# Expert weights in one 32 KB run, result stores on the sync engine, four result buffers

### Which function is being tuned?

```python
def expert_block(args):
    xb, e = args
    hid = jax.nn.silu(xb @ w1[e]) * (xb @ w3[e])     # w1, w3: 1024 x 512
    return hid @ w2[e]                               # w2: 512 x 1024

y_slots = lax.map(expert_block, (x_slots, blk_eid)).reshape(n_blocks * MOE_BLOCK, D)
y_assign = y_slots[dest].astype(jnp.float32) * s_gate[:, None]
return jax.ops.segment_sum(y_assign, s_tok, num_segments=T).astype(x2.dtype)
```

### Which lines change?

The stores move from ACT's instruction stream to SP's, behind the loads that follow `down_done`. There are four buffers `yo` instead of two, with a semaphore each; the two new ones lie over memory that the router used. w1 and w3 of an expert are put side by side in DRAM (`moe_w13`) ahead of the launch, so that an expert's two 2 MB loads of 16 KB per partition become one 4 MB load of 32 KB per partition, into two neighbouring slots. A pair then has four loads instead of six.

```diff
-    m.yo = [sp(512) for _ in range(2)]
+    assert sp.at >= at + 1024
+    m.yo = [sp(512) for _ in range(2)] + [Space(arena, at + 512 * i)(512) for i in range(2)]
...
+    m.wpair = [Space(arena, first + 2 * KT * FF * i)(2 * KT * FF) for i in range(WSLOT // 2)]
...
-PARTS = ("w1", "w3", "w1", "w3", "w2", "w2")
+PARTS = {0: "w13", 2: "w13", 4: "w2", 5: "w2"}
...
 def load_expert(sp, m, G, A, at, i):
     pp, j = at // 6, at % 6
     e = 8 * i + 2 * pp + (j // 2 if j < 4 else j - 4)
-    sp.dma_start(m.w[at % WSLOT], expert_src(A, PARTS[j], e)).then_inc(G[f"e_in{at % WSLOT}"], 16)
+    dst = m.w[at % WSLOT] if j >= 4 else m.wpair[at % WSLOT // 2]
+    sp.dma_start(dst, expert_src(A, PARTS[j], e)).then_inc(G[f"e_in{at % WSLOT}"], 16)
...
     def loads(i, n):
         for x in range(n):
             pp, j = x // 6, x % 6
+            if (x + WSLOT) % 6 not in PARTS:
+                continue
             sp.wait_ge(G["up_done" if j < 4 else "down_done"], 4 * i + pp + 1)
             load_expert(sp, m, G, A, x + WSLOT, i)
+            if j == 4:
+                store(i, pp)
+
+    def store(i, pp):
+        sp.wait_ge(G["yo_ready"], 4 * i + pp + 3)
+        sp.dma_start(y_slots[bass.ds(8 * CAP * i + 2 * CAP * pp, 2 * CAP), :]
+                     .rearrange("r (h c) -> h r c", h=2), m.yo[pp]).then_inc(G[f"y_sent{pp}"], 16)
...
# act_moe
-            act.wait_ge(G["yo_ready"], 4 * i + pp + 3)
-            act.dma_start(y_slots[bass.ds(8 * CAP * i + 2 * CAP * pp, 2 * CAP), :]
-                          .rearrange("r (h c) -> h r c", h=2), m.yo[pr])\
-               .then_inc(G[f"y_sent{pr}"], 16)
...
# dve_moe
-                dve.wait_ge(G[f"y_sent{pr}"], 16 * g + 16)
-                dve.tensor_copy(m.yo[pr], banks[3 + pr][:, :]).then_inc(G["yo_ready"], 1)
+                dve.wait_ge(G[f"y_sent{2 * h + pr}"], 16 * i + 16)
+                dve.tensor_copy(m.yo[2 * h + pr], banks[3 + pr][:, :]).then_inc(G["yo_ready"], 1)
...
# host_layout
+    up = [a.pop(k)[0].reshape(NE, P, KT * FF) for k in ("moe_w1", "moe_w3")]
+    a["moe_w13"] = np.concatenate(up, axis=2)
```

More of the change, by code:

```diff
@@ L916 @@
 MOE_SEMS = ["up_done", "hs_ready", "hid_ready", "ht_turned", "ht_ready", "down_done", "yo_ready",
-            "y_sent0", "y_sent1", "g_ready", "gather_done", "xt_ready", "g_step",
+            "y_sent0", "y_sent1", "y_sent2", "y_sent3", "g_ready", "gather_done", "xt_ready", "g_step",
             "ov_in", "ov_g", "ov_gathered", "ov_xt", "ov_up", "ov_hs", "ov_hid", "ov_turned",
@@ L934, in moe_memory @@
     m.r1 = [sp(T) for _ in range(12)]
+    at = sp.at
     m.prod = sp(T, NG * GE)
@@ L950, in moe_memory @@
     m.ht = sp(FF // P, 2 * CAP)
-    m.yo = [sp(512) for _ in range(2)]
+    assert sp.at >= at + 1024
+    m.yo = [sp(512) for _ in range(2)] + [Space(arena, at + 512 * i)(512) for i in range(2)]
     at = sp.at
+    first = sp.at
     m.w = [sp(KT * FF) for _ in range(WSLOT)]
+    m.wpair = [Space(arena, first + 2 * KT * FF * i)(2 * KT * FF) for i in range(WSLOT // 2)]
     norm_views(m, m.norm_at)
@@ L956, in moe_memory @@
     return m
-PARTS = ("w1", "w3", "w1", "w3", "w2", "w2")
-NLOAD = 6 * NE // 2
+PARTS = {0: "w13", 2: "w13", 4: "w2", 5: "w2"}
 NGRP = NE // 4
@@ L973, in expert_src @@
 def expert_src(A, part, e):
-    k = FF // P if part == "w2" else KT
-    return A["moe_" + part][0][bass.ds(e, 1), :, :].rearrange("a (p k) n -> p (a k n)", k=k)
+    if part == "w2":
+        return A["moe_w2"][0][bass.ds(e, 1), :, :].rearrange("a (p k) n -> p (a k n)", k=FF // P)
+    return A["moe_w13"][bass.ds(e, 1), :, :].rearrange("a p n -> p (a n)")
 def load_expert(sp, m, G, A, at, i):
@@ L982, in load_expert, with expert_in @@
     e = 8 * i + 2 * pp + (j // 2 if j < 4 else j - 4)
-    sp.dma_start(m.w[at % WSLOT], expert_src(A, PARTS[j], e)).then_inc(G[f"e_in{at % WSLOT}"], 16)
+    dst = m.w[at % WSLOT] if j >= 4 else m.wpair[at % WSLOT // 2]
+    sp.dma_start(dst, expert_src(A, PARTS[j], e)).then_inc(G[f"e_in{at % WSLOT}"], 16)
+def expert_in(i, pp, j):
+    return 48 * i + 16 * ((6 * pp + j) // WSLOT) + 16 if j % 2 == 0 else 16 * i + 16
 def loads_of_router(sp, m, G, A):
@@ L998, in loads_of_router, with sp_moe @@
         load(dst, consts[:, cols[name][0]:cols[name][0] + cols[name][1]])
-    for at in range(WSLOT):
+    for at in (0, 2, 4, 5, 6):
         load_expert(sp, m, G, A, at, 0)
-def sp_moe(sp, m, G, A, eb_dram):
+def sp_moe(sp, m, G, A, eb_dram, y_slots):
+    for n in range(4):
+        sp.sem_inc(G[f"y_sent{n}"], 16)
     sp.wait_ge(G["routed"], 1)
@@ L1017, in sp_moe @@
     loads(NIT - 1, 24 - WSLOT)
+    store(NIT - 1, 2)
+    store(NIT - 1, 3)
+    for n in range(4):
+        sp.wait_ge(G[f"y_sent{n}"], 16 * NIT + 16)
     sp.wait_ge(G["eb_in"], 16)
@@ L1025, in sp_moe @@
             sp.wait_ge(G["ov_down"], j + 1)
-            sp.dma_start(m.w[0], expert_src(A, "w1", e)).then_inc(G["ov_in"], 16)
-            sp.dma_start(m.w[1], expert_src(A, "w3", e)).then_inc(G["ov_in"], 16)
+            sp.dma_start(m.wpair[0], expert_src(A, "w13", e)).then_inc(G["ov_in"], 16)
             sp.dma_start(m.w[4], expert_src(A, "w2", e)).then_inc(G["ov_in"], 16)
@@ L1060, in pair @@
         slots = [(6 * pp + j) % WSLOT for j in range(6)]
-        for j in range(4):
-            pe.wait_ge(G[f"e_in{slots[j]}"], 48 * i + 16 * ((6 * pp + j) // WSLOT) + 16)
+        for j in (0, 2):
+            pe.wait_ge(G[f"e_in{slots[j]}"], expert_in(i, pp, j))
         for k in range(KT):
@@ L1114, in pe_moe @@
             pe.wait_ge(G["ov_xt"], j + 1)
-            pe.wait_ge(G["ov_in"], 48 * j + 48)
+            pe.wait_ge(G["ov_in"], 32 * j + 32)
             for k in range(KT):
@@ L1139, in act_moe @@
     act.activation(m.r1[3], m.r1[2], ACT.Exp).then_inc(G["r_exp"], 1)
-    act.sem_inc(G["y_sent0"], 16)
-    act.sem_inc(G["y_sent1"], 16)
     act.sem_inc(G["ov_sent"], 16)
@@ L1169, in act_moe @@
     experts(NIT - 1, True)
-    act.wait_ge(G["y_sent0"], 16 * NGRP + 16)
-    act.wait_ge(G["y_sent1"], 16 * NGRP + 16)
+    for n in range(4):
+        act.wait_ge(G[f"y_sent{n}"], 16 * NIT + 16)
     act.wait_ge(G["routed"], 1)
@@ L1333, in dve_moe @@
         dve.wait_ge(G["gather_done"], 2 * NGRP)
-        dve.wait_ge(G["y_sent0"], 16 * NGRP + 16)
+        dve.wait_ge(G["y_sent0"], 16 * NIT + 16)
         dve.sem_inc(G["ov_step"], 1)
@@ L1356, in _ @@
         def _(sp):
-            sp_moe(sp, m, G, A, eb_dram)
+            sp_moe(sp, m, G, A, eb_dram, y_slots)
         @block.tensor
```

### Where does the old version spend its time?

How to read it: one execution, slowest core, us unless ns; L and a number is a source line. 1 busy time by engine, 2 the same in 40 slices (tenths; PEclk the granted TensorE clock), 3 DMA queues, 4 the chain that set the end, 5 groups by cost and what they waited for, 6 DMA issues and landing times. The chain is left out here.

```text
span 3669.6 us, 29297 instructions
## 1 busy us (share of the span) xinstructions
PE 2984.2 (81%) x12116; PEld 1559.9 (43%) x12116; DVE 673.6 (18%) x1777; ACT 489.9 (13%) x954; POOL 254.9 (7%) x247
## 2 busy tenths in 40 slices
PE   6999999999865455454455449999999999999999
PEld 4666666544642122122122126444444464444443
DVE  1222222210130000100100032332220123321102
ACT  1222232210010000000000021310000113110000
POOL 1000002210000000000000030020000110110000
PEclk9999999999977777787777679899999998999999
DMA  6211111112179998898889841112221211122220
GB/s 199 52 35 52 35 35 52 46 46 92 55 302 428 379 381 345 378 393 358 378 365 393 355 174 71 58 46 69 80 92 69 71 60 68 41 74 80 78 83 35
DMA packets 192664, 587.39 MB, mean 160 GB/s; under 512 B 16434, under 2 KB 142642, under 8 KB 167730
## 3 DMA queue, kind: packets, MB, share of 16 engines
q1 hardware_dynamic: 186210, 569.19, 40.3%
q10 hardware_dynamic: 4160, 8.39, 0.6%
q0 software_dynamic: 2192, 8.39, 0.6%
HBM read 571.26 MB, written 14.68 MB: 160 GB/s over the span
## 5 line engine op out<-in xcount | busy, mean ns | idle before, releaser
L2310 PE MATMUL bank<-arena 128*128 128x512 f32 (+2 forms) x1472 | 608.9, 576 | 9.1 <-DVE arena L1675 9.1
L1068 PE MATMUL bank<-arena 128*32 128x512 f32 x2048 | 264.5, 674 | 224.2 <-DMA arena<-in_moe_w 223.1
L330 PE MATMUL bank<-arena 128*128 128x384 f32 x1280 | 430.9, 489 | 14.3 <-DMA arena<-in_w_in 14.3
L2310 PEld LDWEIGHTS bank<-arena 128*128 128x128 f32 x1472 | 276.0, 191 | 340.1 <-issue 330.1
L330 PEld LDWEIGHTS bank<-arena 128*128 128x128 f32 x1280 | 237.4, 190 | 175.1 <-DMA arena<-in_w_in 14.5
L2319 PE MATMUL bank<-arena 128*128 128x512 f32 x704 | 303.2, 592 | 0.0
L1077 PE MATMUL bank<-arena 128*128 128x128 f32 x128 | 28.8, 366 | 280.6 <-DVE arena L1319 280.6
L1790 PE MATMUL bank<-arena 128*128 128x512 f32 (+3 forms) x736 | 250.2, 498 | 0.0
L1068 PEld LDWEIGHTS bank<-arena 128*32 128x32 f32 x2048 | 75.4, 122 | 411.0 <-issue 411.0
L2319 PEld LDWEIGHTS bank<-arena 128*128 128x128 f32 x704 | 133.1, 189 | 168.4 <-issue 168.4
L1790 PEld LDWEIGHTS bank<-arena 128*128 128x128 f32 x736 | 138.3, 190 | 101.2 <-issue 69.5
(11 more groups left out here) (299 smaller groups left out, 2571.7 us busy)
## 6 DMA issues: line engine op xcount, KB each, us to landing
arena<-in_moe_w SPq DMA_DIRECT2D x192, 2048.0 KB, 24.4
arena<-in_w_up SPq DMA_DIRECT2D x44, 1024.0 KB, 7.7
arena<-in_w_in SPq DMA_DIRECT2D x52, 512.0 KB, 5.7
arena<-in_w_down SPq DMA_DIRECT2D x10, 2048.0 KB, 7.7
arena<-in_w_in SPq DMA_DIRECT2D x12, 1024.0 KB, 5.2
y_slots<-arena ACTq DMA_DIRECT2D x32, 256.0 KB
arena<-in_w_in SPq DMA_DIRECT2D x4, 2048.0 KB, 9.5
arena<-in_w_out SPq DMA_DIRECT2D x4, 2048.0 KB, 8.2
```

Source lines behind the costliest of these rows:

```text
L330: ins = pe.matmul(banks[s % 2][:, 0:CW], m.aT[:, k, tile(t)], w[:, k, :], start=(k == 0), stop=(k == KT - 1))
L1068: ins = pe.matmul(banks[pr][q:q + CAP, :], m.xt[:, k, c:c + CAP], up_view(m, slots[2 * e2 + up])[:, k, :], start=(k == 0), stop=(k == KT - 1))
L2310: ins = pe.matmul(banks[2 * (j % 2) + half][:, part], w[:, k, c0:c0 + P], m.aT[:, k, part], start=(k == 0), stop=(k == KT - 1))
```

### How fast was the old version?

| what | value |
|---|---|
| median of 3 runs | 3670.3 us |
| the profiled execution: time, span | 3671.4 us, 3669.6 us |
| TensorE busy (whole span) | 2984.2 us, 81% |
| VectorE, ScalarE busy | 673.6 us, 489.9 us |
| granted TensorE clock, mean | 0.908 |
| expert loads (L983) | 192 of 2 MB, 24.4 us from issue to landing (median) |
| first and last up matmul (L1068) start | 1067.2 us, 2120.0 us |

### What happened to the run time?

The kernel needs nearly the same time, 0.25% more.

The changed kernel took 3681.9 us (median of 15 runs, 3679.62 to 3684.81) against 3672.8 us before (15 runs); the ratio is 1.0025, with a 95% interval of 1.0017 to 1.0032. The profiled execution has a span of 3678.1 us. What was forecast as 107 us less is 9 us more.

A forecast was written before the change was run, and what follows sets the result against it. The weight stream, interrupted by a chain through the result store, bounds the expert stage; running through at 428 GB/s saves 119 us, less some 12 for gaps, stores and tail: 107 us, so 3563 us, range 3543 to 3608 us.

The forecast's parts named there:

- The weight stream bounds the stage and doesn't run at its rate: Expert stage, about 1067 to 2125 us: weights carried 428 GB/s in one slice, a mean of 372.5 in the ten behind.
- What interrupts it is the chain: Expert stage: VectorE waits 753.4 us for stores, ACT sits behind its copy, TensorE waits 278.9 us, and loads stop.
- A store that lands late, behind loads in the same queue, then holds nobody: Result stores: ACT issues none and a buffer is written again four pairs later instead of two, so late landing delays nobody.
- TensorE's 20 us a pair fit under the stream: Expert pair: TensorE's own work spans about 20 us, while the pair's 12.6 MB need 29.4 us at 428 GB/s.
- The sum, 119 us at 428 GB/s less 12: Ten slices, 342 MB: 798 us instead of 917, 119 us less; some 12 off for gaps, stores and tail leaves 107.
- The 32 KB run counts as nothing: Weight loads: the longer run itself gains nothing, since 16 KB runs already reach the full rate.
- Slower only if the stream fell to 355 GB/s, 3715 us: Ten slices: 32 KB runs with stores in one queue take 963 us; slower by over 0.2% had chance 0.03.

### Why was the prediction wrong?

The main cause: two of the 16 DMA engines carry every result store, whose outermost dimension is the two halves of its columns, and these two set the pace of the expert stage before the change and after it. With each store issued as two stores of 64 rows, which spreads its packets over all engines, the changed kernel fell from 3681.9 to 3538.1 us, and the kernel before, with that edit alone, from 3673.3 to 3542.6 us. With every store issued twice the changed kernel rose to 3834.2 us (one run). The change left the shape of the store as it was, so it couldn't win.

- *The weight stream bounds the stage and doesn't run at its rate.* Right. It ran at about 373 GB/s over 800 us after the change, and at 430 GB/s with stores spread.
- *What interrupts it is the chain: copy waits for store, ACT waits for copy, TensorE waits for the SiLU, and with no slot free the stream runs dry.* This is the step that failed. The chain was there and the change did break it: the copy's wait of 753.4 us for stores is gone, and the turning matmuls wait 28.4 us instead of 278.9. But TensorE then waited 481.6 us for weights, a pair took 34.5 us and the rate stayed. The stream had not run dry for want of issued loads: in the dips of the kernel before and after, the mean busy share of the 16 engines is 0.13, and between 1100 and 2000 us at least two engines are active all the time, behind the others. I read a mean over 16 engines as one stream. The chain was a consequence: in the kernel before, a store's 64 packets on an engine took turns with 16 KB packets of weights, so its landing is estimated at 64 x (0.611 + 0.084) = 44 us, and copies waited up to 37.6 us for it. In the kernel before with stores spread, and nothing else changed, half a store landed in 8.1 us and no copy waited.
- *A store that lands late, behind loads in the same queue, then holds nobody.* Wrong. A store's 64 packets take 5.4 us on each of the two engines that carry it, and the loads wait for these two: the pair took 34.5 us, where the weights alone need 29.2 us on an engine.
- *TensorE's 20 us a pair fit under the stream.* Right: with spread stores a pair takes 29.85 us, and TensorE still waits 13.7 us for weights before the next one.
- *The sum, 119 us at 428 GB/s less 12.* The size of the prize was about right, a little low: the two kernels with spread stores are 131 and 135 us faster than the kernel before. The change didn't collect it.
- *The 32 KB run counts as nothing.* Right: with w1 and w3 loaded apart again the changed kernel took 3683.7 us against 3681.9.
- *Slower only if the stream fell to 355 GB/s, 3715 us.* The direction came true, the way didn't: the stream kept its rate within some 1% (377 GB/s over 800 us before, 373 after). With the stores alone put back on ACT's queue the kernel took 3668.4 us, 13.5 us less than the changed kernel, so issuing them in the queue of the loads costs what was lost. How it costs this stays open: the sync engine's waits for copies, apart from the one behind the last load, make 2.4 us, and store packets that are put off behind the last load still have to land before the stage ends.

### What carries over to other kernels?

Before a DMA wait is put down to who issued the transfer or how many buffers there are, look at a dip in the DMA share: a floor of 2/16 instead of 0 was here the sign that two engines were behind and the rest waited for them. Then look for a transfer with a small outermost dimension: here 256 KB a pair, 2% of the bytes, made the pair 16% longer (34.5 against 29.85 us), since 64 packets landed on each of two engines instead of 8 on each of 16. The Trainium skill, DMA: Bandwidth & Descriptors, section "Rules for kernel authors", asks for an outermost dimension that is a multiple of 16; the kernel before, with 64 rows outermost and nothing else changed, bears it out with 131 us.

### What did the runs show of the hardware?

- Two queues on one engine took turns packet by packet, though the sizes differ: 12 packets of 16 KB against 11 of 2 KB in 4 us. The small packets beside the large ones were therefore slow to land (the copies waited up to 37.6 us for a store). Even so the kernel with four buffers was 13.5 us faster with the stores in a queue of their own than in that of the loads, for a reason that stays open.
- Packets of 32 KB took 1.213 us and packets of 16 KB 0.611 us, about 27 GB/s an engine either way; packets of 2 KB of a store took 84 ns, 24 GB/s. The size of a run made under 1% of difference in these packets, the number of engines set the pace.
- With all engines even, the core drew 430 GB/s over 800 us with stores mixed in, at a busy share of 1.01.
